# Gate and up of four feed-forwards as seven block products each, on normalised x

## The edit

Two feature tiles, called a quad here (11 for each feed-forward), make one block product. The weights and x are each cut in two by two blocks: gate or up (m = 0 or 1) has two feature tiles by two halves of 4 contraction tiles, x has these halves by the two token halves. Gate and up of a quad are 7 products each instead of 8, each product 4 steps of 3 matmuls, so 14 products of 12 matmuls. The blocks that enter them are single blocks (`a11`, `b11`) or sums and differences (`s1` to `s4` of the weights, `t1` to `t4` of x). VectorE makes `s1` to `s4` for each quad and `t1` to `t4` once for each feed-forward. x is normalised first (`dve_scaled`), and its seven block operands, 28 pieces of 320 columns, are split at the entry. Several products run into one PSUM bank; ScalarE copies the sum out in the middle of that chain (`act_hold`), TensorE waits for the copy (`r_cp`), and VectorE adds a copy to another bank (`dve_block`). The down product of the quad before is cut up: one group of 6 matmuls, at two places two, behind each product, on two banks in place of four. The low parts of the 14 weight blocks are made by VectorE (8) and GpSimd (6). Everything in SBUF is laid out anew in one arena, so that the first weights of the projections behind a feed-forward are loaded after its last weights are split, and keys and values go out and come back.

```diff
+CHAIN = ("a11", "a12", "s2", "s1", "s3", "a22", "s4")
+MOVING = ("b11", "b21", "t2", "t1", "t3", "t4", "b22")
+SUMS = (2, 3, 4, 6)
+STEADY = [(m, j) for m in range(2) for j in range(7)]
+ENTRY = [(0, 0), (1, 0), (0, 1), (1, 1)] + [(0, j) for j in range(2, 7)] + [(1, j) for j in range(2, 7)]
+PRODUCTS = 14
+OPENS = {(j, 0, True, 1) for j in (0, 1, 3)}
+CLOSES = {(j, 3, True, 0) for j in (1, 5, 6)}
+SUMMED, SINGLES = 8, 6
+COMBOS = [(n, k) for n in ("b11", "b21", "t2", "t1", "t3", "t4", "b22") for k in range(4)]
+COMBO_AT = {x: n for n, x in enumerate(COMBOS)}
...
+    def factor(m, j):
+        first, second = piece(2 * m), piece(2 * m + 1)
+        return {0: first[:, 0:512], 1: first[:, 512:1024], 2: first[:, 0:512], 3: s1t[:, lot(m, 512)],
+                4: second[:, 0:512], 5: second[:, 512:1024], 6: first[:, 512:1024]}[j]
+    def groups_after(n):
+        return [n] if n < 6 else [6, 7] if n == 6 else [14, 15] if n == 13 else [n + 1]
...
+    def bank_of(m, j):
+        b = 3 * m + (0, 1, 0, 2, 0, 0, 2)[j]
+        return psa[:, b, 0:HT] if b < 4 else psb[:, b - 4, 0:HT]
+    def pe_product(pe, i, c, pos, it=None):
+        q = QUADS * i + c
+        m, j = order_of(c)[pos]
+        if j in SUMS:
+            pe.wait_ge(wl_v, count(it, SUMMED, SUMMED * q + rank(c, pos) + 1))
+        else:
+            pe.wait_ge(wl_p, count(it, SINGLES, SINGLES * q + rank(c, pos) + 1))
+        if j == 0 and q:
+            if m == 0:
+                pe.wait_ge(silu_done, count(it, 4, 4 * q - 2))
+            else:
+                pe.wait_ge(prod_done, count(it, 4, 4 * q - 1))
+        if j == 1 and q:
+            pe.wait_ge(c_out[m], count(it, 3, 3 * q - 2))
+        if j == 3:
+            if c == 0:
+                pe.wait_ge(n_std, 2 * (SUM_OF[N_FFN[i]] + 1))
+            if q:
+                pe.wait_ge(c_out[m], count(it, 3, 3 * q))
+        if j in (2, 4, 5):
+            pe.wait_ge(r_cp[m], count(it, 3, 3 * q + {2: 1, 4: 2, 5: 3}[j]))
+        if j == 6:
+            pe.wait_ge(c_out[m], count(it, 3, 3 * q + 2))
+        hi, lo = ring(pos)
+        xx = moving[MOVING[j]]
+        for k in range(4):
+            if c == 0:
+                pe.wait_ge(b_lo, 28 * i + COMBO_AT[MOVING[j], k] + 1)
+            for w, v in ((hi, 1), (lo, 0), (hi, 0)):
+                last = nc.tensor.matmul(bank_of(m, j), w[:, lot(k, P)], xx[v][:, k, :], start=(j, k, w is hi, v) in OPENS,
+                                        stop=(j, k, w is hi, v) in CLOSES, skip_group_check=True)
+        last.then_inc(p_mm, 1)
+    def pe_down(pe, i, c, g, d, h, it=None):
+        q = QUADS * i + c
+        pe.wait_ge(x_upd, count(it, GROUPS, OUT_BASE[f"ffn{i}"] + GROUPS * c + g - 1))
+        if g in (0, 1) or d % 4 == 0:
+            pe.wait_ge(act_split, count(it, 4, 4 * q + 3 + h))
+            pe.wait_ge(d_lo, count(it, 2, 2 * q + 1 + d // 4))
+        hi, lo = down_slot(d // 4)
+        for m in range(2):
+            w = lot(2 * (d % 4) + m, P)
+            f = 2 * (c % 2) + m
+            last = mm3(psb[:, 2 + g % 2, 0:HT], (hi[:, w], lo[:, w]), (act_hi[:, f, half(h)], act_lo[:, f, half(h)]), m == 0, m == 1)
+        last.then_inc(out_mm, 1)
+    def pe_quad(pe, i, c, it=None):
+        for n in range(PRODUCTS):
+            pe_product(pe, i, c, n, it)
+            for g in groups_after(n):
+                pe_down(pe, i, c - 1, g, g // 2, g % 2, it)
...
+    def act_hold(act, i, c, m, j, it=None):
+        q = QUADS * i + c
+        act.wait_ge(p_mm, count(it, PRODUCTS, PRODUCTS * q + order_of(c).index((m, j)) + 1))
+        nc.scalar.activation(held[m][{0: 0, 2: 1, 4: 2}[j]], bank_of(m, 0), ACT.Copy).then_inc(r_cp[m], 1)
+    def act_silu(act, i, c, mh, it=None):
+        q = QUADS * i + c
+        if mh == (1, 0):
+            act.wait_ge(p_mm, count(it, PRODUCTS, PRODUCTS * q + order_of(c).index((0, 5)) + 1))
+            src = bank_of(0, 0)
+        else:
+            act.wait_ge(c_out[0], count(it, 3, 3 * q + {(0, 0): 1, (1, 1): 2, (0, 1): 3}[mh]))
+            src = gate[mh]
+        nc.scalar.activation(gate[mh], src, ACT.Silu).then_inc(silu_done, 1)
...
+    def dve_sum(dve, i, c, m, names, it=None):
+        if c == QUADS:
+            return
+        q = QUADS * i + c
+        first, second, s1 = piece(2 * m), piece(2 * m + 1), s1t[:, lot(m, 512)]
+        for name in names:
+            if name == "s1":
+                dve.wait_ge(f_landed[2 * m + 1], count(it, 16, 16 * (q + 1)))
+                x0, x1, op, out = second[:, 0:512], second[:, 512:1024], ALU.add, s1
+            elif name == "s3":
+                dve.wait_ge(f_landed[2 * m], count(it, 16, 16 * (q + 1)))
+                x0, x1, op, out = first[:, 0:512], second[:, 0:512], ALU.subtract, second[:, 0:512]
+            elif name == "s2":
+                dve.wait_ge(s_sum[m], count(it, 4, 4 * q + 1))
+                dve.wait_ge(wl_p, count(it, SINGLES, single_done(i, c, m, 0)))
+                x0, x1, op, out = s1, first[:, 0:512], ALU.subtract, first[:, 0:512]
+            else:
+                dve.wait_ge(s_sum[m], count(it, 4, 4 * q + 3))
+                dve.wait_ge(wl_p, count(it, SINGLES, single_done(i, c, m, 1)))
+                x0, x1, op, out = first[:, 512:1024], first[:, 0:512], ALU.subtract, first[:, 512:1024]
+            nc.vector.tensor_tensor(out, x0, x1, op).then_inc(s_sum[m], 1)
...
+    def dve_factor(dve, i, c, pos, it=None):
+        if pos >= PRODUCTS:
+            c, pos = c + 1, pos - PRODUCTS
+            if c == QUADS:
+                return
+        q = QUADS * i + c
+        m, j = order_of(c)[pos]
+        dve.wait_ge(f_hi, count(it, PRODUCTS, PRODUCTS * q + pos + 1))
+        hi, lo = ring(pos)
+        nc.vector.tensor_tensor(lo, factor(m, j), hi.bitcast(F32), ALU.subtract).then_inc(wl_v, 1)
+    def dve_block(dve, i, c, m, mh, it=None):
+        q = QUADS * i + c
+        j, kept, copies = {(0, 0): (1, 0, 1), (1, 1): (4, 2, 3), (0, 1): (6, 1, 2)}[mh]
+        dve.wait_ge(p_mm, count(it, PRODUCTS, PRODUCTS * q + order_of(c).index((m, j)) + 1))
+        dve.wait_ge(r_cp[m], count(it, 3, 3 * q + copies))
+        src = bank_of(m, 1 if mh == (0, 0) else 3)
+        nc.vector.tensor_tensor((gate, up)[m][mh], src, held[m][kept], ALU.add).then_inc(c_out[m], 1)
...
+    def dve_quad(dve, i, c, it=None):
+        low = lambda pos: dve_factor(dve, i, c, pos, it)
+        sums = lambda cc, m, names: dve_sum(dve, i, cc, m, names, it)
+        def outs(n):
+            for g in groups_after(n):
+                dve_out(dve, count(it, GROUPS, OUT_BASE[f"ffn{i}"] + GROUPS * (c - 1) + g + 1), 2 + g % 2, g // 2, g % 2, 0.5)
+        dve_hide(dve, i, c - 1, (0, 1), it)
+        sums(c, 1, ("s1", "s3"))
+        outs(0)
+        dve_block(dve, i, c, 0, (0, 0), it)
+        low(6)
+        outs(1)
+        sums(c, 1, ("s2",))
+        outs(2)
+        outs(3)
+        sums(c, 1, ("s4",))
+        dve_block(dve, i, c, 0, (1, 1), it)
+        low(9)
+        outs(4)
+        low(10)
+        outs(5)
+        dve_block(dve, i, c, 0, (0, 1), it)
+        low(11)
+        outs(6)
+        sums(c + 1, 0, ("s1", "s3"))
+        outs(7)
+        dve_block(dve, i, c, 1, (0, 0), it)
+        low(13)
+        outs(8)
+        sums(c + 1, 0, ("s2",))
+        dve_product(dve, i, c, (0, 0), it)
+        outs(9)
+        dve_hide(dve, i, c, (0, 0), it)
+        outs(10)
+        sums(c + 1, 0, ("s4",))
+        dve_block(dve, i, c, 1, (1, 1), it)
+        dve_product(dve, i, c, (1, 1), it)
+        low(16)
+        outs(11)
+        dve_product(dve, i, c, (1, 0), it)
+        low(17)
+        dve_hide(dve, i, c, (1, 1), it)
+        outs(12)
+        dve_block(dve, i, c, 1, (0, 1), it)
+        dve_product(dve, i, c, (0, 1), it)
+        low(18)
+        dve_hide(dve, i, c, (1, 0), it)
+        outs(13)
...
+    def dve_scaled(dve, i, d, h):
+        s = N_FFN[i]
+        dve.wait_ge(n_rstd, 2 * SUM_OF[s] + h + 1)
+        nc.vector.scalar_tensor_tensor(out=xn[:, d, half(h)], in0=x[:, d, half(h)], scalar=consts[:, DT * s + d:DT * s + d + 1],
+                                       in1=rstd[:, half(h)], op0=ALU.mult, op1=ALU.mult).then_inc(x_n, 1)
+    def dve_combo(dve, i, name, ks=range(4)):
+        for k in ks:
+            dve.wait_ge(b_hi, 28 * i + COMBO_AT[name, k] + 1)
+            nc.vector.tensor_tensor(moving[name][1][:, k, :], combo(name, k), moving[name][0][:, k, :].bitcast(F32), ALU.subtract).then_inc(b_lo, 1)
+    def dve_turned(dve, i, name, k):
+        b11, b12, b21, b22 = xn[:, k, half(0)], xn[:, k, half(1)], xn[:, 4 + k, half(0)], xn[:, 4 + k, half(1)]
+        if name == "t1":
+            dve.wait_ge(b_lo, 28 * i + COMBO_AT["b11", k] + 1)
+            dve.wait_ge(x_n, 16 * i + 9 + 2 * k)
+            out, x0, x1 = b11, b12, b11
+        elif name == "t2":
+            dve.wait_ge(x_n, 16 * i + 10 + 2 * k)
+            dve.wait_ge(t_sum, 16 * i + 2 * k + 1)
+            out, x0, x1 = t2t[:, k, :], b22, b11
+        elif name == "t3":
```

(164 more changed lines are left out.)

820 lines of the change are left out of this document (457 added, 363 removed).

## What the kernel has to compute

```python
def swiglu(x, w_gate, w_up, w_down):
    return (jax.nn.silu(x @ w_gate) * (x @ w_up)) @ w_down
...
    for layer in range(DEPTH):          # DEPTH = 2
        x = x + FFN_RES * swiglu(rms_norm(x, P['ffn_norm1'][layer]), ...)
        h = rms_norm(x, P['mix_norm'][layer])
        ...                             # attention, y
        x = x + y
        x = x + FFN_RES * swiglu(rms_norm(x, P['ffn_norm2'][layer]), ...)
        if layer == N_A_LAYERS - 1:
            kv = (rms_norm(x, P['kv_norm']) @ P['w_kv_shared'])
```

## Baseline

| | before |
|---|---|
| median of 3 runs | 2693.25 us (2686.8 to 2695.6) |
| the profiled execution: span of the trace | 2689.5 us |
| TensorE busy | 2610.2 us, 97% of the span, 16432 matmuls |
| VectorE busy | 1196.9 us, 45% |
| ScalarE busy | 774.4 us, 29% |
| GpSimd busy | 843.4 us, 31% |
| chain that ended last, by engine | TensorE 91%, VectorE 4%, issue 2% |

### One profiled run, no edit

One profiled execution on the slowest core, in us unless ns is written; L12 is line 12 of the kernel. 1 busy time (PEld: TensorE's weight loads), 2 busy tenths in 40 slices (PEclk: granted clock), 3 DMA queues, 4 the chain that ended last, 5 costly groups with the idle time before them and its releaser, 6 DMA issues.

```text
span 2689.5 us, 42307 instructions
## 1 busy us (share of the span) xinstructions
PE 2610.2 (97%) x16432; PEld 2424.4 (90%) x16432; DVE 1196.9 (45%) x2408; ACT 774.4 (29%) x1526; POOL 843.4 (31%) x476
## 2 busy tenths in 40 slices
PE   6999999999999999999999999999999999999997
PEld 6999999985667999999999999999954789999997
DVE  6434344663364544344364343435343344434344
ACT  4221222332264322222234222222243223221223
POOL 4332433451010333433334333233311034333432
PEclk9999999998999999999999999999955599999998
DMA  4222223244232132222214222221210212222211
GB/s 152 79 70 70 87 68 94 77 160 139 91 101 65 56 95 71 79 68 87 70 32 137 71 70 75 66 93 47 87 48 0 87 56 88 77 70 70 85 55 39
DMA packets 73069, 210.66 MB, mean 78 GB/s; under 512 B 8336, under 2 KB 22704, under 8 KB 72336
## 3 DMA queue, kind: packets, MB, share of 16 engines
q1 hardware_dynamic: 72976, 209.42, 24.4%
HBM read 191.09 MB, written 18.30 MB: 78 GB/s over the span
## 4 chain that ended last, share of the span: by engine, by line
PE 91%; DVE 4%; issue 2%; ACT 1%; POOL 1%; DMA 1%; SPq 0%; DVEq 0%; ACTq 0%; POOLq 0%
PE psa L330 17%; PE psa L331 17%; PE psa L332 17%; PE psb L330 9%; PE psb L331 9%; PE psb L332 9%; PE psb L1327 2%; PE psa L1302 2%; PE psa L1079 1%; PE psb L1098 1%; DVE split L411 1%; PE psb L952 1%; PE psb L1314 1%; PE psa L921 1%; PE psb L1086 1%
## 5 line engine op out<-in xcount | busy, mean ns | idle before, releaser
L330 PE MATMUL psa<-split,wa 128*128 128x320 f32 (+1 forms) x3120 | 967.3, 310 | 42.8 <-DVE split L411 20.4
L331 PE MATMUL psa<-split,wa 128*128 128x320 f32 (+1 forms) x3104 | 956.7, 308 | 0.0
L332 PE MATMUL psa<-split,wa 128*128 128x320 f32 (+1 forms) x3104 | 956.4, 308 | 0.0
L330 PEld LDWEIGHTS psa<-split,wa 128*128 128x128 f32 x3120 | 587.6, 188 | 48.3 <-DVE split L411 20.4
L317 POOL TENSOR_TENSOR wa<-raw,wa 128x1024 fp32r<-128x1024 f32 x211 | 503.3, 2406 | 378.6 <-ACT wa L309 378.6
L317 POOL TENSOR_TENSOR wb<-raw,wb 128x1024 fp32r<-128x1024 f32 (+1 forms) x99 | 235.0, 2374 | 1191.6 <-ACT wb L309 1191.6
L331 PEld LDWEIGHTS psa<-split,wa 128*128 128x128 f32 x3104 | 583.7, 188 | 1.3 <-issue 0.4
L332 PEld LDWEIGHTS psa<-split,wa 128*128 128x128 f32 x3104 | 583.8, 188 | 0.0
L608 DVE SCALAR_TENSOR_TENSOR xs<-psb,xs 128x320 f32<-128x320 f32 x736 | 349.6, 488 | 275.2 <-PE psb L332 275.2
L330 PE MATMUL psb<-acts,wb 128*128 128x320 f32 x1408 | 435.3, 309 | 1.1 <-DVE xs L608 0.9
L332 PE MATMUL psb<-acts,wb 128*128 128x320 f32 x1408 | 433.0, 308 | 0.0
(11 more groups left out here) (197 smaller groups left out, 2343.4 us busy)
## 6 DMA issues: line engine op xcount, KB each, us to landing
raw<-in_w SPq DMA_DIRECT2D x310, 512.0 KB, 3.9
park<-xs SPq DMA_DIRECT2D x2, 2560.0 KB, 9.0
xs<-park SPq DMA_DIRECT2D x2, 2560.0 KB, 9.1
work<-in_c_latT SPq DMA_DIRECT2D x8, 512.0 KB, 3.7
work<-in_c_lat SPq DMA_DIRECT2D x8, 512.0 KB, 3.6
xs<-in_x SPq DMA_DIRECT2D x2, 1280.0 KB, 8.6
y_out<-xs SPq DMA_DIRECT2D x8, 320.0 KB, 3.1
work<-q_park SPq DMA_DIRECT2D x16, 128.0 KB, 2.4
```

What stands on the lines that cost most here:

```text
L330: nc.tensor.matmul(ps, w[0], xx[1], start=first, stop=False)
L331: nc.tensor.matmul(ps, w[1], xx[0], start=False, stop=False)
L332: return nc.tensor.matmul(ps, w[0], xx[0], start=False, stop=last)
```

## Forecast, written ahead of the run

TensorE was taken as the bound: 2693 us, less 155 for matmuls taken out, plus 80 for the entries and 10 for waits for copies in mid-chain, gives 2628 us; 8 times in 10 between 2570 and 2710 us.

## Measured

The kernel now needs 0.73% less time.

The kernel after takes 2672.31 us (median of 4 runs, 2670.36 to 2675.07) beside 2692.28 us for the kernel before (4 runs, 2686.8 to 2695.6): a ratio of 0.9927, with a 95% interval from 0.9913 to 0.9941. It is 20 us faster. The profiled execution of the kernel after took 2675.07 us, its span is 2673.3 us.

A forecast was written before the change was run, and what follows sets the result against it.

The forecast's parts named there:

- the entry behind the key projection: Start of the feed-forward behind the key projection: 5 us more, since much of the new VectorE work hides there.
- the end of a feed-forward: Last down step of each feed-forward: the prediction has no sum for time given back there.
- The start of the program: First feed-forward's entry, one of three priced at 25 us more each for VectorE work around the first quad.
- The matmuls taken out: All quads: 24 of 288 matmuls go, 1056 over 4 x 11 quads, about 155 us, all on the path.
- VectorE in the steady quads: Each quad: VectorE needs about 30 of 38.7 us, 13.6 of it for 16 sums and low parts; TensorE stays the bound.
- The other way that it named: Each quad: 16 operations at 3.08 ns a column, VectorE 41 to 42 us, about 2770 us; slower in all: chance 0.12.
- Waits for copies in mid-chain: TensorE waiting for copies of sums in the middle of product chains: 10 us allowed in all.
- The entries: Feed-forward starts: 50 to 58 us of VectorE work around a first quad of 25 us; 80 us given back.

## Looking back

### Why the kernel gained 20 us and not the 65 us of the prediction

The main cause of the measured outcome: the seven products take 154.8 us of matmuls away, all on the path, and 138.5 us of it come back, nearly all where a feed-forward begins and ends. An entry is the time from the end of the projection ahead (or the start of the program) to the last gate and up matmul of the first quad, a tail that of the last down step. About 101 us come back in the four entries, and in the last three for the larger part because normalised x and the block operands must be made before and among the first quad's products: with that work, VectorE's and ScalarE's, cut to a tenth in these three, their entries fell from 55.1, 52.0 and 55.7 us to 41.0, 42.2 and 40.1 us and the kernel to 2626.5 us. That is 39 of the 68 us that these three give back. About 31 us come back in the tails, whose two banks are freed by additions that stand in VectorE's order behind the next norm: with the norm's low parts put five groups later, three tails lost 15.3 us.

The prediction allowed 90 us to come back, 80 in the entries and 10 in mid-chain. Two steps of it failed: the entry behind the key projection, priced at 5 us because much would hide, gave back 25 us; and the end of a feed-forward, priced at nothing, gave back 31 us. The start of the program adds 8 us over its price.

**The matmuls taken out: right.** 155 us were forecast from 1056 matmuls at 146.5 ns. The traces have 1056 fewer (15376 for 16432), 154.8 us, and in the steady quads (all from the second on, up to the tail) 84.9 of 91.5 us are really won.

**VectorE in the steady quads: right.** The prediction put 30 of 38.7 us a quad on VectorE and held TensorE for the bound. From 1050 to 1250 us TensorE is busy for all of the 200 us and VectorE for 144.46, which is 28 us a quad. The parts were less exact than their sum: the 16 sums and low parts took 1.0 us each and not 0.85, while the four products of gate and up took 0.49 us each and not the 0.85 that their 3.4 us stand for. The other way that it named, by which VectorE would have bound every quad for 2770 us, needed 1.6 us for each of the 16; only one sum in four took as much (1.94 us).

**Waits for copies in mid-chain: the size near, the place wrong.** 10 us were allowed. The steady quads lose 6.6 us in all, 5.9 of it in four waits for a low part of the activations close behind the entries, and none for a copy: with a group of the down step between two products, a sum is read in the middle of its chain for nothing. In the first quads, where no such group stands between, one copy in each stands behind ScalarE's high parts of operands, and TensorE waits 13.8 us for the four. These are part of the 101 us.

**The entries: the step that failed most clearly.** Three were priced at 25 us more each and the one behind the key projection at 5 us, because much would hide under the projection. They gave back 33 (start of the program), 22, 25 (behind the key projection) and 21 us. The second and fourth came 3 to 4 us under their price, the start was 8 us above it, and the one behind the projection was wrong by 20 us. The operands' work does begin under the projection, but VectorE runs one order, and the projection's last eviction stands in it behind the scalings, differences and sums. The projection's last matmul starts at 1415.40 us, the eviction at 1426.97 us, and the first product waits 11.81 us for its bank. With the operands cut, the time ahead of the first product fell from 12.0 to 3.5 us and the rest of that entry only from 40.0 to 38.7 us.

**The tails: a term that was missing.** The prediction had no sum for the end of a feed-forward. The down step's 192 matmuls there fell to 108, 15.8 us, but the tails take 25.9, 26.6, 26.7 and 21.2 us. Before, they lost 1 to 3 us each over their matmuls; now they lose 10.0, 10.7, 10.8 and 5.4 us. That is 31 us more, which no term held. ScalarE converts the next projection's weights before the high part, VectorE waits 2.21 us for it and takes 2.65 us for the low part, and TensorE waits 4.09 us for the addition behind. The other half of the 31 us was not taken out by any run.

**What the entries are not.** Taking the scalings off the wait for the root mean square shortened only the start of the program (4.9 us); the second and fourth entries fell by 0.3 and 1.1 us. Moving the second quad's sums behind two urgent low parts only shifted a gap. Filling the gaps with matmuls, so that the clock stayed up, left an entry of 55.06 us at 54.93 us.

**Open.** With the operands cut, an entry still takes 40 to 42 us for 24.6 us of matmuls. The trace names waits for low parts of weights first (13.0 us in those three entries), but cutting those was not tried. Of the 33 us at the start of the program 13 pass before the first product, which begins at 28.09 us and not at 14.94; with the scalings off the norm's wait it still began at 25.81 us, as two sums of weights ahead of it then ran beside GpSimd at 1.75 us each (0.68 us in the kernel after). How GpSimd, busy for 8.54 us of a 55 us entry, would change it was not tried either.

### What to carry to other kernels

A scheme with fewer products paid in the steady state here and was charged at the borders: list for every border (start, behind each projection, end) what its new operands cost on the engine that makes them, and what waits behind that work in the engine's one order, evictions of the stage before above all. "Hidden under the stage ahead" holds only if nothing that the next stage needs stands behind the hidden work. Price the end of a stage too: when its matmuls shrink from 192 to 108, additions that were hidden behind them are no longer.

### What the runs showed of the hardware

An instruction of VectorE can take several times its usual time beside GpSimd. In the second entry the low parts of operands take 0.48 us each, but one took 1.57 us; it lies on this instruction of GpSimd, in the timeline:

```profile
940.41 1.31 POOL L788 TENSOR_TENSOR wa<-raw,wa 128x512 fp32r<-128x512 f32 x1 [23.29 <-ACT wa L643]
```

Ahead of the third feed-forward four scalings took 0.54 us each while GpSimd was idle; of the next eight, four beside GpSimd took 1.58 us each and the others 0.54 us. The Trainium skill states in "SBUF — State Buffer", section "SBUF: two separate sides", that a VectorE instruction with two inputs in SBUF and a GpSimd instruction that reads SBUF lock each other out of a shared pair of ports for a whole instruction; the trace agrees: the operation that takes 0.48 us alone began 0.09 us behind GpSimd's instruction of 1.31 us and ended 0.35 us behind its end.

A reciprocal of 320 columns takes VectorE 2.15 us, more than four times an operation with two inputs (0.48 us). Behind gaps the granted clock fell to its lower level, 1.2 of 2.4 GHz: in the first tail matmuls started 267 ns apart instead of 147 ns, and a product of 12 matmuls in the second entry took 3.54 us at 948.18 us and 1.92 us at 961.44 us. In the second and fourth entries that cost no time, since filling the gaps changed nothing, and a stretch at half clock is thus no proof that the clock is what it lost.
